# The first query weight ahead of squares, a new order in the late heads, and GpSimd's low parts cut into pieces

## The edit

ScalarE's order is not changed in the first stage: VectorE makes the low part of the first query weight (`stream(0)`) ahead of two sums of squares, and `stream(1)` ahead of another. In the attention stage the key product `k2c2` stands ahead of the transposes for the layer norm (`lnt`), and `weigh(2)` ahead of `fold_out(0)`; VectorE and ScalarE follow with new orders of theirs. The first weight of the output projection is split on ScalarE earlier (`split_hi2(0)`), the second later. Ring entry 17 goes from GpSimd to VectorE, and GpSimd makes its low parts in pieces of 256 columns: four for a ring entry, eight for one of `split_lo2`.

```diff
-POOL_RING = (6, 7, 14, 16, 17)
+POOL_RING = (6, 7, 14, 16)
+POOL_CUT = D // 4
 FILL = [...
-        "k1c0", "k1c1", "k1c2", "k2c0", "k2c1", "lnt", "k2c2", "ot0", ...
+        "k1c0", "k1c1", "k1c2", "k2c0", "k2c1", "k2c2", "lnt", "ot0", ...
# gpsimd
-                nc.gpsimd.tensor_tensor(t[:, 1, :], source2(m), t[:, 0, :].bitcast(F32), ALU.subtract).then_inc(lo2_pool, 1)
+                for c0 in range(0, 2 * D, POOL_CUT):
+                    c = slice(c0, c0 + POOL_CUT)
+                    ins = nc.gpsimd.tensor_tensor(t[:, 1, c], source2(m)[:, c], t[:, 0, c].bitcast(F32), ALU.subtract)
+                ins.then_inc(lo2_pool, 1)
...
+                for c0 in range(0, D, POOL_CUT):      # the same in split_ring
...
-            split_ring(SC_E[1, 1])
# scalar
+            key_hi(2, (1,))
             act.wait_ge(ln_step, 3)
             nc.scalar.activation(ln_log[:, :], ln_ve[:, :], ACT.Ln).then_inc(ln_act, 1)
...
-            key_hi(2, (1,))
             stream(15)
...
+            split_hi2(0)
             key_hi(3, (1,))
             key_again(6)
+            weights_hi(5)
             stream(17)
-            split_hi2(0)
-            weights_hi(5)
             normalized(1)
...
             stream(18)
+            mixed_hi(1)
             exp(6)
-            mixed_hi(1)
-            split_hi2(1)
             exp(7)
             weights_hi(6)
+            split_hi2(1)
# vector
+                if n == len(PIECES) - 1:
+                    stream(0)
                 if n > KT:
                     add_squares(k, 0)
                 if n >= KT + 4:
...
-            stream(0)
+            stream(1)
             add_squares(5, 1)
-            stream(1)
...
+            weights_lo(2)
+            key_evac(2, 2)
             norm_statistics()
-            weights_lo(2)
+            key_lo(2, (1,))
             layer_norm()
-            key_evac(2, 2)
-            key_lo(2, (1,))
             out_sum(2)
             stream(15)
             row_max(4)
+            weights_lo(3)
             mixed_lo(0)
             key_lo(2, (2,))
-            weights_lo(3)
...
             weights_lo(5)
-            row_max(6)
+            stream(17)
             short_evac(1, 0)
...
             mixed_lo(1)
+            row_max(6)
+            row_max(7)
             short_lo(0)
-            row_max(7)
             short_evac(1, 1)
             short_evac(1, 2)
+            weights_lo(6)
             split_lo2(1)
-            weights_lo(6)
# tensor
+            keys(2, 2)
             conv_by_tokens()
-            keys(2, 2)
+            weigh(2)
             fold_out(0)
-            weigh(2)
```

More of the change, by code:

```diff
@@ L116 @@
 FILL = ["ssq", "q", "bc2", "qt", "conf00", "conf01", "bc0", "conf10", "conf11", "bc1", "sc00", "sc01", "k0c0", "k0c1", "k0c2", "sc02",
-        "k1c0", "k1c1", "k1c2", "k2c0", "k2c1", "lnt", "k2c2", "ot0", "k3c0", "lnb", "k3c1", "pw", "k3c2", "sc10", "ot1", "sc11", "sc12"]
+        "k1c0", "k1c1", "k1c2", "k2c0", "k2c1", "k2c2", "lnt", "ot0", "k3c0", "lnb", "k3c1", "pw", "k3c2", "sc10", "ot1", "sc11", "sc12"]
 BC = [2, 0, 1]
@@ L551, in split_ring @@
                 pool.wait_ge(ring_hi, e + 1)
-                nc.gpsimd.tensor_tensor(w_lo[:, e % 2, :], raw[:, raw_slot(WV + e), 0:D], w_hi[:, e % 2, :].bitcast(F32),
-                                        ALU.subtract).then_inc(ring_lo_pool, 1)
+                for c0 in range(0, D, POOL_CUT):
+                    c = slice(c0, c0 + POOL_CUT)
+                    ins = nc.gpsimd.tensor_tensor(w_lo[:, e % 2, c], raw[:, raw_slot(WV + e), c], w_hi[:, e % 2, c].bitcast(F32), ALU.subtract)
+                ins.then_inc(ring_lo_pool, 1)
                 ring_split[0] += 1
```

## What the kernel has to compute

```python
hn = _rmsnorm(h, mix_norm_g[l])
proj = hn @ w_in[l]
q, k, v, f_logit, conf_a, conf_gate, sc_b, sc_c, sc_u = jnp.split(proj, splits, axis=-1)
log_f = jax.nn.log_sigmoid(f_logit + b_forget[l])
attn = _fox_attention(q, k, v, log_f)          # softmax(q k^T / 8 + c_q - c_k, causal) v, 8 heads of 64
glu = conf_a * jax.nn.sigmoid(conf_gate)
dw = _causal_dwconv(glu, w_conf_dw[l]) + b_conf_dw[l]                     # 31 taps, 256 channels
conf = jax.nn.silu(_layernorm(dw, conf_ln_g[l], conf_ln_b[l])) @ w_conf_pw[l] + b_conf_pw[l]
sc = sc_b * _causal_dwconv(sc_c * sc_u, w_sc_conv[l])                     # 3 taps
h = h + jnp.concatenate([attn, conf, sc], axis=-1) @ w_out[l]
hn = _rmsnorm(h, mlp_norm_g[l])
h = h + jnp.square(jax.nn.relu(hn @ w_mlp1[l])) @ w_mlp2[l]               # 4096 hidden
```

## Baseline

| | before |
|---|---|
| time, median of 3 runs | 292.8 us (292.54 to 293.36) |
| the profiled execution's own time | 292.97 us |
| its span on the slowest core (core 6) | 291.2 us (the others 287.4 to 289.9) |
| PE busy | 276.7 us (95%) |
| DVE, ACT, POOL busy | 227.6 (78%), 196.2 (67%), 74.6 us (26%) |
| granted TensorE clock, mean of core 6 | 0.978 |

### Profiler output for the unedited kernel

The page is one execution under the profiler, slowest core; times in us unless marked ns, Lnnn a source line. Parts: engine busy times, 40 slices in busy tenths (PEclk is TensorE's granted clock), DMA queues, the critical chain, the costliest instruction groups (busy, mean ns, idle before and its releaser), DMA issues.

```text
span 291.2 us, 4421 instructions; the slowest of 8 cores (287.4 to 291.2 us)
## 1 busy us (share of the span) xinstructions
PE 276.7 (95%) x1681; PEld 247.2 (85%) x1681; DVE 227.6 (78%) x291; ACT 196.2 (67%) x270; POOL 74.6 (26%) x104
## 2 busy tenths in 40 slices
PE   7999989999999999999899799999999999999991
PEld 7999969899999999988899798778888887777871
DVE  2789992667989898998772877899686878869764
ACT  3879942863334866837757958899776878776933
POOL 0000002023088888936005645000600000000000
PEclk9999998899999999999999689999999999999998
DMA  6999254044027102020548819469999999999901
GB/s 140 289 307 319 88 149 141 0 141 134 16 66 237 55 21 72 2 73 5 171 168 289 309 32 327 141 248 322 308 313 354 341 357 341 344 349 330 351 21 72
DMA packets 12021, 56.36 MB, mean 194 GB/s; under 512 B 1480, under 2 KB 2632, under 8 KB 7392
## 3 DMA queue, kind: packets, MB, share of 16 engines
q1 hardware_dynamic: 12000, 56.08, 58.1%
HBM read 55.55 MB, written 0.52 MB: 193 GB/s over the span
## 4 chain that ended last, share of the span: by engine, by line
PE 40%; DVE 20%; DMA 19%; ACT 12%; issue 5%; POOL 2%; SPq 1%; ACTq 0%; DVEq 0%; POOLq 0%
DMA raw_r<-in_w 10%; PE ps L1403 9%; PE ps L1404 9%; PE ps L1405 9%; DVE slot L1250 5%; PE ps L1502 4%; DMA raw_x<-in_w 4%; DMA x_raw<-in_xt 4%; PE ps L1617 3%; ACT slot L874 3%; ACT x L655 2%; DMA raw<-in_w_v 2%; DVE pt L1224 2%; ACT x_raw L630 2%; DVE sc L1101 2%
## 5 line engine op out<-in xcount | busy, mean ns | idle before, releaser
L1250 DVE TENSOR_TENSOR slot<-raw_r,slot 128x2048 fp32r<-128x2048 f32 (+1 forms) x19 | 42.6, 2244 | 9.6 <-ACT slot L874 9.6
L874 ACT ACTIVATE slot<-raw_r 128x2048 fp32r<-128x2048 f32 (+1 forms) x20 | 36.5, 1832 | 12.1 <-DMA raw_r<-in_w 12.1
L1403 PE MATMUL ps<-wv_hi,x 128*116 128x256 f32 (+1 forms) x144 | 41.7, 290 | 0.7 <-DVE x L1010 0.7
L1405 PE MATMUL ps<-wv_hi,x 128*116 128x256 f32 (+1 forms) x144 | 40.7, 283 | 0.0
L1404 PE MATMUL ps<-wv_lo,x 128*116 128x256 f32 (+1 forms) x144 | 40.6, 282 | 0.0
L1250 DVE TENSOR_TENSOR slot<-raw_x,slot 128x2048 fp32r<-128x2048 f32 (+1 forms) x15 | 32.0, 2146 | 5.5 <-ACT slot L874 5.4
L1403 PE MATMUL ps<-x,w_hi 128*128 128x348 f32 x96 | 31.6, 329 | 0.0
L874 ACT ACTIVATE slot<-raw_x 128x2048 fp32r<-128x2048 f32 (+1 forms) x15 | 26.8, 1797 | 6.4 <-DMA raw_x<-in_w 5.9
L1404 PE MATMUL ps<-x,w_hi 128*128 128x348 f32 x96 | 30.9, 322 | 0.0
L1405 PE MATMUL ps<-x,w_lo 128*128 128x348 f32 x96 | 30.8, 321 | 0.0
L1403 PE MATMUL ps<-slot,hn_hi 128*128 128x512 f32 x64 | 26.0, 406 | 1.2 <-DVE slot L1250 0.9
(11 more groups left out here) (216 smaller groups left out, 683.0 us busy)
## 6 DMA issues: line engine op xcount, KB each, us to landing
raw_r<-in_w SPq DMA_DIRECT2D x19, 1024.0 KB, 10.6
raw_x<-in_w SPq DMA_DIRECT2D x14, 1024.0 KB, 10.3
raw<-in_w SPq DMA_DIRECT2D x19, 512.0 KB, 3.9
direct<-in_w SPq DMA_DIRECT2D x3, 1024.0 KB, 7.2
x_raw<-in_xt SPq DMA_DIRECT2D x8, 290.0 KB, 11.7
x_raw<-in_xt SPq DMA_DIRECT2D x8, 232.0 KB, 7.9
raw<-in_w_v SPq DMA_DIRECT2D x4, 260.0 KB, 6.7
raw<-in_w_v SPq DMA_DIRECT2D x2, 520.0 KB, 9.2
```

The source lines that it names most:

```text
L874: nc.scalar.activation(slot2[m % SLOT2][:, 0, c], source2(m)[:, c], ACT.Copy).then_inc(hi2_done, 1)
L1250: nc.vector.tensor_tensor(t[:, 1, c], source2(m)[:, c], t[:, 0, c].bitcast(F32), ALU.subtract).then_inc(lo2_done, 1)
L1403: nc.tensor.matmul(dst, stat[0], mov[0], start=first, stop=False)
L1405: return nc.tensor.matmul(dst, stat[1], mov[0], start=False, stop=last)
```

## Expected

TensorE, busy for 95% of the span, was taken to bound the kernel, its rare waits being removable. Queries 0.7, middle heads 1.7 and heads 5 to 7 1.0 sum to 3.4 us: 289.5 us predicted, range 287.3 to 292.2 us.

## Measured

Change in run time: -0.47%.

| | before | after |
|---|---|---|
| time, median of 20 runs each, taken together | 293.5 us | 292.14 us (290.44 to 294.73) |
| ratio, with its 95% interval | | 0.9953 (0.9935 to 0.997) |
| the profiled execution's own time | 292.97 us | 292.8 us |
| its span on the slowest core, which is core 6 in both | 291.2 us | 291.0 us |
| spans of the eight cores | 287.4 to 291.2 us | 283.8 to 291.0 us |

The kernel became faster by 0.47%, about 1.4 us. The forecast was 3.4 us.

The account below looks back on a forecast made before the run.

Parts of the forecast that it names:

- First stage: Queries: low part of first query weight ahead of two sums of squares removes TensorE's 1.4 us wait; 0.7 us net.
- Middle heads: Fold no longer waits for layer norm's result, nor head 3's weights behind a key's low part; 1.7 us together.
- Heads 5 to 7: New order removes about 1.8 us of waits; later keys leave 0.5 us net, plus about 0.5 us for clock.
- the forecast took off 1.3 us: Heads 5 to 7: copy of first output weight now ahead of the keys, which come some 1.3 us later.
- the 0.5 us counted: Heads 5 to 7: about 0.5 us gained from a granted clock that falls less often.
- The sum up to the MLP: Gains of queries, middle heads and heads 5 to 7 added: 0.7 + 1.7 + 1.0 = 3.4 us.
- Shorter GpSimd instructions should block VectorE for less time; I count nothing: GpSimd's pieces: VectorE blocked for less time, but no gain counted, as TensorE is full there.
- The MLP keeps TensorE full, so I take nothing back: MLP: its loads start relative to the attention's end, so none of the 3.4 us is lost.
- way to the other side: Head 6's scores wait 3 us for keys, clock falls, row maximum lags 2 us: 294.0 us; slower by over 0.3%: 0.09.

## Afterwards

### Why the gain was less than half of the forecast

The main cause of the outcome: the new orders brought the cores to the MLP 3.5 us earlier in the mean (184.9 to 181.4 us), and the cut of one GpSimd low part into eight instructions then took most of that back. That low part, of a 128x2048 weight early in the MLP, took 8.0 to 10.1 us instead of 4.6 to 5.0 us; TensorE waited 1.3 to 3.7 us for it, and on five of the eight cores ran at 1.2 GHz for some microseconds behind the wait. With this one low part made by a single instruction again and all else as changed, the kernel took 288.52 us, 0.9824 of the kernel before, where the change as made has 0.9953. And the cut of both 128x2048 weights' low parts, put into the kernel before alone, made it slower, by a ratio of 1.0076.

Point by point, with the gain of each stage taken as the mean over the eight cores, in one profiled execution of each kernel, between two points of TensorE's order that have the same work ahead of them in both kernels:

- **First stage, forecast 0.7 us: missed.** VectorE makes the low part of the first query weight ahead of squares. The wait for it went from 1.43 to 0.26 us on core 6, but TensorE then waits 0.83 us for the second one. The sum of both is 1.1 us after. Over the eight cores the mean was 0.9 us before and 0.9 us after, and TensorE comes to the first product of attention weights and values at 112.6 us before and 112.5 after: 0.1 us gained. The prediction saw that the second weight would take over but counted one sum of 0.75 us as won in full; most cores had less than 1.4 us to win.
- **Middle heads, forecast 1.7 us: right, 1.5 us measured.** The waits for the layer norm's result (0.6 us) and for the weights of head 3 (1.1 us) are gone on every core. New waits of 0.3 to 0.5 us each, for a copied key and for the read of one, took part of it. The first matmul of the convolution module's output projection starts at 148.1 us before and 146.4 after, so 1.65 us were won by then, 1.5 of them in this stage.
- **Heads 5 to 7, forecast 1.0 us: too small, 1.9 us measured, and made up otherwise.** The waits of 1.1 us for the normalised heads at the second gather and of 0.7 us for the weights of head 5 are gone on every core. The scores of head 6, whose keys now stand behind the copy of the first output weight, lost nothing of the gain on four cores and 0.3 to 1.3 us on the other four, 0.35 us in the mean, where the forecast took off 1.3 us. Against that, waits of 0.8 us for the normalised heads at the third gather and of 0.3 us for exponentials near 165 us are new, and the forecast had neither. The clock gave more than the 0.5 us counted where it had fallen: between 150 and 175 us it was 0.86 on three cores before, 0.93 on two and 1.00 on three, and is 1.00 on all eight after. The three cores that had 0.86 won 2.5 to 2.7 us in this stage, the three that had 1.00 won 1.4 to 1.8 us.
- **The sum up to the MLP, forecast 3.4 us: 3.5 us measured.** That is in part luck: 0.6 us too much in the first stage and 0.9 us too little in the last cancel.
- **"Shorter GpSimd instructions should block VectorE for less time; I count nothing": the step that failed, twice over.** First, the cut of the first 128x2048 weight is a condition of the new order. Without it GpSimd's whole instruction of 4.5 us starts 0.27 us ahead of a key's low part, which then takes 4.6 us instead of 0.8 (core 2); TensorE waits 3.4 to 4.9 us, and the kernel is slower than before the change (1.0043 with the 128x2048 weights whole, 1.005 with all whole). Second, the same cut acts on a low part in the MLP that nobody waited for: it was ready 1.3 to 1.7 us ahead of TensorE before the change, and the cut alone costs 1.0 us, with 2 to 4.6 us more for VectorE's instructions. The prediction gave the engines beside TensorE slack and asked only what the pieces give to VectorE, and never what they cost GpSimd when VectorE is busy.
- **"The MLP keeps TensorE full, so I take nothing back": failed through the same cut**, not through the transfers. With that low part whole TensorE was busy for all of 190 to 215 us on every core although it came 3.4 us earlier in the mean. The prediction's way to the other side, in which the scores of head 6 wait 3 us for keys behind a late transfer, showed its wait only in the kernels with GpSimd's first 128x2048 low part whole, and there by GpSimd's hold on VectorE.

In the runs, VectorE and GpSimd keep each other waiting for whole instructions when both read two operands from SBUF: a 0.5 us instruction took 4.61 us behind one of GpSimd, and a GpSimd piece of 0.74 us took up to 2.87 us around one of VectorE. The Trainium skill states this in "SBUF — State Buffer", section "SBUF: two separate sides": the port pair that both share is an exclusive lock, held for the whole instruction by whoever starts first, for a VectorE instruction with two inputs in SBUF and a GpSimd instruction that reads SBUF. The traces agree with it in both directions. The page's section "Who interferes with whom" adds that a VectorE instruction with at most one input in SBUF, outside its 2-port performance modes, doesn't contend; the trace agrees here too, as the low part of the attention weights, which reads PSUM and one SBUF tensor, took 1.36 us while GpSimd's pieces ran (core 6, 156.8 us) and without them.

What stays open: how the 1.9 us of heads 5 to 7 divide between waits and clock. The cores that had kept their clock point to about 1.6 us for the waits and 1 us for the clock where it had fallen lowest, an estimate from one trace of each kernel and not measured by a kernel of its own.

### What to carry to other kernels

Cutting a long GpSimd instruction is no neutral tidying: at each cut a waiting VectorE instruction gets in, so VectorE's longest wait shrinks to one piece and GpSimd's own result comes later by a whole VectorE instruction for each one that arrives. Cut where a short VectorE instruction on the critical path becomes ready just behind GpSimd's start, and leave whole what is itself waited for while VectorE streams large tiles. This kernel holds one case of each: the low part of the first 128x2048 weight and that of the one in the MLP. With only the first cut it took 288.52 us, with both cut 292.14, with both whole 294.55.
Before counting a reordering as won, look for what becomes ready at the same moment in the new order, and at the slack of each result downstream: here 1.6 us of slack on core 6 (the low part ready at 208.9 us in the kernel before, wanted at 210.5) stood against 3 to 5 us of added length.

### What the hardware showed that was not expected

- Eight pieces of 256 columns took 5.62 us undisturbed, 7.7 to 8.0 us with one VectorE instruction of 2.29 us between them and 9.7 to 10.2 us with two. The whole took 4.6 us when it started free, whatever VectorE had ready behind it, and VectorE's instruction then took up to 3.8 us instead of 2.3. The order of arrival decided who paid.
- The whole took 5.0 us instead of 4.6 where VectorE's instruction before it was still running: on core 1 of the kernel before GpSimd's starts at 200.36 us, VectorE's ends at 200.88, and GpSimd's takes 5.02 us; on core 0, with none running, 4.63 us.
- In the kernel after, a wait of TensorE of 3.3 us or more was followed by a granted clock of 0.50, the 1.2 GHz level, on all five cores that had it, and cost them about 1.7 us more (an estimate from the windows of core 6); the three cores with a wait of 1.3 us at the same place kept 1.00. A wait alone doesn't decide it. With the pieces put into the kernel before, core 5 waited 3.3 us there and kept 1.00, and in the kernel before all eight cores had the same waits of 1.1 and 0.7 us near 160 us, behind which the clock fell on five of them and not on the other three.
